# Another order for the half-chunks of a gated linear recurrence, with second copies of its temporaries

## The chip, the cores and the metric

The kernel runs on the eight cores of one Trainium2 chip, one sequence of the batch on each core, with no exchange between the cores. The metric is the device time in microseconds of the slowest core.

## The reference, cut to what matters

One layer of a streaming encoder: a norm with modulation, one input projection into five parts, a recurrent group (RG-LRU) beside an attention group, an output projection, and a gated MLP. The recurrent group is what the change touches:

```python
def rg_lru_group(xr, gr, conv_w, conv_b, wa, ba, wx, bx, lam):
    xc = causal_dwconv(xr, conv_w, conv_b)                  # width 4
    xb = xc.reshape(bsz, seq, RNN_BLOCKS, RNN_BLOCK_W)
    r = sigmoid(einsum('bsnc,ncd->bsnd', xb, wa) + ba)
    i = sigmoid(einsum('bsnc,ncd->bsnd', xb, wx) + bx)
    log_a = RG_C * r * log_sigmoid(lam)
    a = exp(log_a)
    mult = sqrt(-expm1(2.0 * log_a))
    bterm = mult * (i * xc)
    h = scan over time of (h * a + bterm)
    return h * gelu(gr)
...
h = modulate(rmsnorm(x, norm1_g[l]), sh1, sc1)
xr, gr, q, k, v = split(h @ w_in[l])
y_rnn = rg_lru_group(xr, gr, ...)
y_att = chunk_attention_group(q, k, v, rel_bias[l])
```

SEQ is 2048, D_MODEL 1024, the recurrent width 512.

## The kernel before, in words

Features lie on the 128 partitions and time along the free axis, so the recurrence has four chunks of 128 features (`j`), each cut into two halves of 1024 time steps (`hf`): eight half-chunks. Every instruction goes through one helper, `sch.op`, which appends it to the list of its engine in the order of the program text. It adds the semaphore waits for the tiles (`Buf`) that the instruction reads and writes. Each engine runs its own list in order. So the order in which the text emits instructions is the order on each engine.

The input projection is cut into units. A unit is eight matmuls of 512 columns into one PSUM bank (`inproj_fm`, `inproj_v`), the banks 0 to 2 being taken in turn, and the reading out of that bank. For `xr`, q, k and v one instruction reads it, on ACT and on DVE in turn; for `gr` the GELU needs ACT, DVE, ACT and DVE one after another, with two buffers `gt`. The 16 units of `xr` come first. The other 64 (16 of `gr`, 16 of q, 16 of k, 16 of v) come from the generator `inproj_rest`, which goes on with eight pieces of the modulation (`mod_piece`, each with a piece of `ada_w`) and then the attention.

The recurrence comes from a second generator, `rglru_all`, which calls `rglru_chunk` for each `j`. A half-chunk is, in order: convolution (one ACT instruction, then three on DVE, the last of which writes `t_xcb`); gate matmuls (two with `wabd` into banks 4 and 5, two with `wxbd` into 6 and 7) with two tanh and two exp on ACT; `C` on DVE, a sqrt on ACT, a product, the scan and a copy of the carry on DVE; the product into `gg` on DVE. Its four `yield`s divide it in this way. `t_acc`, `t_xcb`, `t_A`, `t_C` and `t_D` have one copy each, `t_B` has two. A loop draws one step of the recurrence and then two of the other generator:

```python
        while not (da and db):
            if not da:
                try:
                    next(ga)
...
                for _ in range(2):
                    try:
                        next(gb)
```

The weights of the projections and of the modulation (1 MB pieces) pass through a ring `wring` of three slots. `piece_slot` issues the load of the piece two ahead, on POOL's queue; it waits until the matmuls that read its slot are done. The functions `sqrt` and tanh/exp lie in different tables of ACT, and a table load is put in where they alternate.

Of the kernel before, what the change touches and what calls it, by code (L numbers as in the profile page):

```python
# [5 lines left out]
F32 = mybir.dt.float32  # L6
BF16 = mybir.dt.bfloat16
ALU = mybir.AluOpType
AF = mybir.ActivationFunctionType

S = 2048
D = 1024
# [94 lines left out]
def build_program(debug=False, stop_at=None):  # L107
    nc = bass.Bass("TRN2", target_bir_lowering=False)
    sch = Sched()

    def din(name, shape):
        return nc.dram_tensor(name, list(shape), F32, kind="ExternalInput").ap()
# [9 lines left out]
    cw = din("cw", [128, 16])  # L122
    cb = din("cb", [128, 4])
# [28 lines left out]
    def alloc(name, shape, dt, at=None):  # L152
        nbytes = int(np.prod(shape[1:])) * (4 if dt == F32 else 2)
        if at is None:
            at = off[0]
            off[0] += (nbytes + 31) // 32 * 32
            assert off[0] <= SB_END, (name, off[0])
        return nc.alloc_sbuf_tensor_at(name, list(shape), dt, offset=at)
# [5 lines left out]
    def pslot(name, n):  # L164
        PC[name] = (pc[0], n)
        pc[0] += n
        assert pc[0] <= 576
        return prm[:, PC[name][0]:PC[name][0] + n]
# [9 lines left out]
    p_cw = pslot("cw", 16)  # L178
    p_cb = pslot("cb", 4)
    p_ba = pslot("ba", 4)  # L180
    p_bx = pslot("bx", 4)
    p_lam = pslot("lam", 4)
    p_cl = pslot("cl", 4)
    p_cl2 = pslot("cl2", 4)
# [3 lines left out]
    p_carry = pslot("carry", 4)  # L188
# [3 lines left out]
    b_prm = {k: Buf("prm_" + k) for k in PC}  # L192
# [6 lines left out]
    wabd = alloc("wabd", [128, 512], BF16)  # L199
    wxbd = alloc("wxbd", [128, 512], BF16)  # L200
    b_wabd, b_wxbd = Buf("wabd"), Buf("wxbd")
# [7 lines left out]
    xrp = alloc("xrp", [128, 4, 2056], BF16, at=XR0)  # L209
    gg = alloc("gg", [128, 4, 2048], BF16, at=XR0 + 16448)  # L210
# [5 lines left out]
    b_xr = [Buf("xr%d" % i) for i in range(4)]  # L216
    b_gg = [Buf("gg%d" % i) for i in range(4)]
# [7 lines left out]
    b_v = [Buf("v%d" % i) for i in range(16)]  # L225
    TMP0 = off[0]
    t_acc = alloc("t_acc", [128, 1024], F32)
    t_xcb = alloc("t_xcb", [128, 1024], BF16)
    t_A = alloc("t_A", [128, 1024], F32)
    t_B = [alloc("t_B%d" % i, [128, 1024], F32) for i in range(2)]  # L230
    t_C = alloc("t_C", [128, 1024], F32)
    t_D = alloc("t_D", [128, 1024], F32)
    b_acc, b_xcb, b_A, b_C, b_D = Buf("acc"), Buf("xcb"), Buf("A"), Buf("C"), Buf("D")
    b_B = [Buf("B0"), Buf("B1")]
    rstd = alloc("rstd", [128, 2048], F32, at=TMP0)
    sqb = [alloc("sqb%d" % i, [128, 2048], BF16, at=TMP0 + 8192 + 4096 * i) for i in range(2)]
    b_rstd = Buf("rstd")
    b_sq = [Buf("sq0"), Buf("sq1")]
# [5 lines left out]
    b_et = [Buf("et0"), Buf("et1")]  # L244
    gt = [alloc("gt%d" % i, [128, 512], F32) for i in range(2)]
    b_gt = [Buf("gt0"), Buf("gt1")]
    rden = alloc("rden", [128, 512], F32)
    b_rden = Buf("rden")
    STAGEA_END = off[0]

    off[0] = STAGE0
# [25 lines left out]
    psum = nc.alloc_psum_tensor("psum", [128, 4096], F32)  # L277
    b_bank = [Buf("bank%d" % i) for i in range(8)]

    def bank(i, n=512, c0=0):  # L280
        return psum[:, i * 512 + c0:i * 512 + c0 + n]
# [7 lines left out]
    def act(out, in_, func, reads, writes, bias=None, scale=None):  # L289
        kw = {}  # L290
        if bias is not None:
            kw["bias"] = bias
        if scale is not None:
            kw["scale"] = scale
        return sch.op("act", lambda h, o=out, i=in_, f=func, kw=kw: h.activation(o, i, f, **kw), reads=reads, writes=writes)  # L295

    def tt(eng, out, a, b, op, reads, writes):
        return sch.op(eng, lambda h, o=out, a=a, b=b, op=op: h.tensor_tensor(o, a, b, op), reads=reads, writes=writes)  # L298
# [7 lines left out]
    def stt(eng, out, a, s, b, op0, op1, reads, writes):  # L306
        return sch.op(eng, lambda h, o=out, a=a, s=s, b=b, op0=op0, op1=op1: h.scalar_tensor_tensor(o, a, s, b, op0, op1),  # L307
                      reads=reads, writes=writes)

    def mm_group(mms, reads, writes):  # L310
        def fn(h, mms=mms):
            ins = None
            for (o, l, r, st, sp_) in mms:
                ins = h.matmul(o, l, r, start=st, stop=sp_)  # L314
            return ins
        return sch.op("pe", fn, reads=reads, writes=writes)
# [17 lines left out]
    def _chk(name):  # L334
        if stop_at == name:
            raise _Stop()

    try:
# [100 lines left out]

        _chk('p1')  # L440
        sch.alias(b_xr + b_gg + b_q + b_k, b_x)
        sch.alias([b_acc, b_xcb, b_A, b_C, b_D] + b_B, b_sq + [b_rstd] + b_et)
        for j in range(4):
            sch.op("dve", lambda h, j=j: h.memset(xrp[:, j, 0:8], 0.0), writes=[b_xr[j]])

# [60 lines left out]
                    inproj_fm(piece, mc, t)  # L506

        _chk('p2a')
        def rglru_chunk(j):
            for hf in range(2):  # L510
                c0 = hf * 1024
                act(t_acc[:], xrp[:, j, 8 + c0:8 + c0 + 1024], AF.Identity, [b_xr[j], b_prm["cw"], b_prm["cb"]], [b_acc],
                    bias=p_cb[:, j:j + 1], scale=p_cw[:, j * 4 + 3:j * 4 + 4])
                for k in range(3):
                    src = xrp[:, j, 5 + k + c0:5 + k + c0 + 1024]
                    if k < 2:
                        stt("dve", t_acc[:], src, p_cw[:, j * 4 + k:j * 4 + k + 1], t_acc[:], ALU.mult, ALU.add,
                            [b_xr[j], b_prm["cw"], b_acc], [b_acc])
                    else:
                        stt("dve", t_xcb[:], src, p_cw[:, j * 4 + k:j * 4 + k + 1], t_acc[:], ALU.mult, ALU.add,  # L520
                            [b_xr[j], b_prm["cw"], b_acc], [b_xcb])
                yield
                mm_group([(bank(4 + t), wabd[:, j * 128:(j + 1) * 128], t_xcb[:, t * 512:(t + 1) * 512], True, True) for t in range(2)],
                         [b_wabd, b_xcb], [b_bank[4], b_bank[5]])
                mm_group([(bank(6 + t), wxbd[:, j * 128:(j + 1) * 128], t_xcb[:, t * 512:(t + 1) * 512], True, True) for t in range(2)],
                         [b_wxbd, b_xcb], [b_bank[6], b_bank[7]])
                act(t_A[:], psum[:, 2048:3072], AF.Tanh, [b_bank[4], b_bank[5], b_prm["ba"]], [b_A], bias=p_ba[:, j:j + 1], scale=0.5)
                act(t_C[:], psum[:, 3072:4096], AF.Tanh, [b_bank[6], b_bank[7], b_prm["bx"]], [b_C], bias=p_bx[:, j:j + 1], scale=0.5)
                act(t_B[hf][:], t_A[:], AF.Exp, [b_A, b_prm["cl2"]], [b_B[hf]], bias=p_cl2[:, j:j + 1], scale=p_cl2[:, j:j + 1])
                act(t_A[:], t_A[:], AF.Exp, [b_A, b_prm["cl"]], [b_A], bias=p_cl[:, j:j + 1], scale=p_cl[:, j:j + 1])  # L530
                yield
                stt("dve", t_C[:], t_C[:], 1.0, t_xcb[:], ALU.add, ALU.mult, [b_C, b_xcb], [b_C])
                act(t_B[hf][:], t_B[hf][:], AF.Sqrt, [b_B[hf]], [b_B[hf]], bias=1.0 / 16, scale=-1.0 / 16)
                tt("dve", t_C[:], t_C[:], t_B[hf][:], ALU.mult, [b_C, b_B[hf]], [b_C])
                sch.op("dve", lambda h, j=j: h.tensor_tensor_scan(t_D[:], t_A[:], t_C[:], p_carry[:, j:j + 1], ALU.mult, ALU.add),  # L535
                       reads=[b_A, b_C, b_prm["carry"]], writes=[b_D])
                sch.op("dve", lambda h, j=j: h.tensor_copy(p_carry[:, j:j + 1], t_D[:, 1023:1024]), reads=[b_D], writes=[b_prm["carry"]])
                yield
                tt("dve", gg[:, j, c0:c0 + 1024], gg[:, j, c0:c0 + 1024], t_D[:], ALU.mult, [b_gg[j], b_D], [b_gg[j]])
                yield  # L540

        TR = {0: (0, 1), 1: (0, 3), 2: (0, 5), 3: (0, 7), 4: (0, 7), 5: (2, 7), 6: (4, 7), 7: (6, 7)}
        pi = [0]
# [66 lines left out]
        def inproj_rest():  # L610
# [15 lines left out]
                mod_piece(i)  # L626
                yield
            yield from attention()

        def rglru_all():  # L630
            for j in range(4):
                yield from rglru_chunk(j)

        ga, gb = rglru_all(), inproj_rest()
        da = db = False
        while not (da and db):
# [195 lines left out]
        for hf in range(2):  # L832
            h2h = h2b[hf]
            bh2 = b_h2[hf]
            for f in range(NFC):
                for part in range(2):
# [7 lines left out]
                    for t in range(2):  # L844
                        for kc in range(8):
# [16 lines left out]
                           reads=[b_halo[1 - hf]], writes=[bhz[0]])  # L862
# [146 lines left out]
```

How the kernel before makes its waits and increments, by code:

```python
            def body(h, ops=ops, e=e):  # L920
                for waits, fn, dma in ops:
                    for s_, c_ in waits:
                        h.wait_ge(sems[s_], c_)
                    if fn is None:
                        continue
                    ins = fn(h)
                    if dma is not None:
                        ins.then_inc(sems[dma], 16)
                    else:
                        ins.then_inc(sems[e], 1)
```

## Time and profile before

| what | value |
|---|---|
| median of 3 runs | 1191.86 us (1187.67 to 1192.16) |
| the profiled execution | 1191.06 us |
| its span, core 5 (the slowest of eight, 1169.0 to 1189.5) | 1189.5 us |
| busy share of the span: PE, DVE, ACT, POOL | 72%, 51%, 40%, 25% |
| mean granted TensorE clock of core 5 | 0.901 |
| first convolution of the recurrence to the end of the v projection | 132.84 to 322.41 us |
| then, until the attention starts | 322.41 to 370.88 us |

PE is TensorE's matmuls, DVE is VectorE, ACT is ScalarE, POOL is GpSimd. Times in the views count from the start of the span. The time of a run is that of the slowest core; the profiled execution's own time is 1.6 us above its span. PEclk is the granted clock as a share of 2.4 GHz: 1.00 is the upper level, 0.50 is 1.2 GHz. Matmuls overlap, so the time from start to start is the useful one for them; the ends are modelled.

### The profile page before, as it was taken

Reading aid. Unit: us, or ns where it says so; the run is one execution under the profiler, and the core shown is the slowest. Engines: PE = TensorE matmul, PEld = TensorE weight load, DVE = VectorE, ACT = ScalarE, POOL = GpSimd, SP = SyncE. Lnnn points to the kernel's source line nnn. Section 1 sums busy time; section 2 is a strip of 40 time slices with the busy share of each in tenths; the row PEclk is TensorE's granted clock in tenths of the full one; section 3 lists DMA queues with packets and bytes.
Section 4 is the critical chain, followed back from the end, with each engine's and each line's share of the span. In section 5 each row is a group of like instructions: output and inputs, shape, how many; then the busy total and the mean of one; then the engine's idle time right before and its main releaser. Section 6 shows DMA issues by size and latency. Waiting matters only on the chain.

```text
span 1189.5 us, 13303 instructions; the slowest of 8 cores (1169.0 to 1189.5 us)
## 1 busy us (share of the span) xinstructions
PE 859.5 (72%) x4416; PEld 360.7 (30%) x4416; DVE 610.1 (51%) x740; ACT 472.0 (40%) x658; POOL 294.3 (25%) x231
## 2 busy tenths in 40 slices
PE   0034855877715999889349999978999976675993
PEld 0012321333311333334013334433444432332440
DVE  0015365565601444522349999845338879494113
ACT  1055445646402555612255545531136555331003
POOL 1000000000010000000206676542235567274210
PEclk9986968999955999999669999989999999787997
DMA  9980221122099000000957888859967768923863
GB/s 167 261 116 1 37 44 19 17 36 36 4 153 128 1 1 1 1 1 1 177 79 98 110 102 89 82 58 134 112 57 75 75 111 145 179 29 32 76 63 141
DMA packets 168434, 90.69 MB, mean 76 GB/s; under 512 B 140336, under 2 KB 161200, under 8 KB 167344
## 3 DMA queue, kind: packets, MB, share of 16 engines
q0 software_dynamic: 158576, 56.14, 44.3%
q1 hardware_dynamic: 9792, 33.71, 9.7%
q8 instruction: 37, 0.61, 0.2%
q14 instruction: 29, 0.24, 0.1%
HBM read 137.58 MB, written 8.39 MB: 123 GB/s over the span
## 4 chain that ended last, share of the span: by engine, by line
PE 47%; DVE 20%; DMA 15%; ACT 9%; issue 6%; POOL 1%; DVEq 1%; ACTq 0%; SPq 0%; POOLq 0%
PE psum L314 47%; DVE cacc L307 10%; DMA wring<-ada_w 7%; DMA dring<-w_down 3%; DMA x2h<-xT 2%; DMA uring<-w_up 2%; DVE t_acc L307 2%; DMA wabd<-wa_bd 2%; DVE t_D L535 2%; ACT pbuf L295 1%; DVE xfull L307 1%; ACT L295 1%; ACT cacc L295 1%; DVE gt L307 1%; ACT rstd L295 1%
## 5 line engine op out<-in xcount | busy, mean ns | idle before, releaser
L314 PE MATMUL psum<-h2h,uring 128*128 128x512 bf16 x1408 | 318.6, 387 | 57.2 <-DVE cacc L307 26.4
L307 DVE SCALAR_TENSOR_TENSOR cacc<-psum,prm,cacc 128x1022 f32<-128x1022 f32 x176 | 225.4, 1281 | 56.1 <-ACT cacc L295 39.2
L314 PEld LDWEIGHTS psum<-h2h,uring 128*128 128x128 bf16 x1408 | 138.0, 99 | 236.5 <-issue 82.6
L314 PE MATMUL psum<-hy,wring 128*128 128x512 bf16 x640 | 159.1, 402 | 52.2 <-ACT hy L295 24.8
L314 PE MATMUL psum<-gbuf,dring 128*128 128x512 bf16 x704 | 158.7, 388 | 27.1 <-POOL gbuf L298 20.4
L287 POOL DMA_DIRECT2D uring<-w_up x88 | 80.3, 914 | 273.9 <-issue 204.4
L298 POOL TENSOR_TENSOR gbuf<-cacc,cacc 128x1024 bf16<-128x1024 f32 x44 | 103.6, 2354 | 117.2 <-DVE prm L861 91.6
L314 PEld LDWEIGHTS psum<-hy,wring 128*128 128x128 bf16 x640 | 64.6, 103 | 141.3 <-issue 77.2
L295 ACT ACTIVATE cacc<-psum,prm 128x1024 f32<-128x1024 f32 x88 | 105.9, 1203 | 0.0
L314 PEld LDWEIGHTS psum<-gbuf,dring 128*128 128x128 bf16 x704 | 69.7, 100 | 116.1 <-issue 38.1
L295 ACT ACTIVATE pbuf<-psum 128x1024 bf16<-128x1024 f32 (+1 forms) x112 | 77.2, 703 | 55.5 <-PE psum L314 54.1
L307 DVE SCALAR_TENSOR_TENSOR cacc<-prm,cacc 128x2 f32<-128x2 f32 x176 | 91.2, 518 | 9.2
L592 DVE RECIPROCAL rden<-psum 128x512 f32<-128x512 f32 x16 | 53.7, 3358 | 73.5 <-PE psum L314 73.5
L314 PE MATMUL psum<-c_bf,wring 128*128 128x1 bf16 x384 | 11.8, 165 | 101.7 <-DMA wring<-ada_w 98.8
L307 DVE SCALAR_TENSOR_TENSOR x2h<-psum,prm,x2h 128x512 f32<-128x512 f32 x32 | 24.0, 751 | 117.0 <-PE psum L314 117.0
L295 ACT ACTIVATE cacc<-cacc 128x1024 f32<-128x1024 f32 x44 | 46.5, 1057 | 87.2 <-DVE cacc L307 53.4
L295 ACT ACTIVATE prm<-psum 128x2 f32<-128x2 f32 x176 | 21.6, 168 | 125.0 <-PE psum L314 111.4
L295 ACT ACT_TABLE_LOAD x25 | 32.1, 1283 | 89.2 <-PE psum L314 71.8
L287 POOL DMA_DIRECT2D dring<-w_down x48 | 41.5, 878 | 104.8 <-PE psum L314 104.8
L295 ACT ACTIVATE sq<-x2h 128x1024 bf16<-128x1024 f32 x24 | 24.6, 1048 | 103.9 <-PE psum L314 58.4
L314 PE MATMUL psum<-Etab,ident_bf 128*128 128x512 bf16 (+1 forms) x224 | 52.5, 318 | 0.0
L298 DVE TENSOR_TENSOR prm<-psum,prm 128x4 f32<-128x4 f32 x12 | 1.9, 162 | 88.9 <-PE psum L314 88.9
(87 smaller groups left out, 814.2 us busy)
## 6 DMA issues: line engine op xcount, KB each, us to landing
uring<-w_up POOLq DMA_DIRECT2D x88, 256.0 KB, 5.3
wring<-ada_w POOLq DMA_DIRECT2D x12, 1024.0 KB, 18.8
xfull<-xT SPq DMA_DIRECT2D x8, 1024.0 KB, 16.4
x2h<-xT SPq DMA_DIRECT2D x16, 512.0 KB, 9.4
dring<-w_down POOLq DMA_DIRECT2D x32, 256.0 KB, 5.9
ntmp<-xT SPq DMA_DIRECT2D x16, 512.0 KB, 5.2
outT<-x2h SPq DMA_DIRECT2D x16, 512.0 KB, 3.2
wring<-w_in POOLq DMA_DIRECT2D x5, 1024.0 KB, 17.6
```

The source lines that it names most:

```text
L287: return sch.op("pool", lambda h, o=out, i=in_: h.dma_start(out=o, in_=i), reads=reads, writes=writes, dma=sem)
L295: return sch.op("act", lambda h, o=out, i=in_, f=func, kw=kw: h.activation(o, i, f, **kw), reads=reads, writes=writes)
L298: return sch.op(eng, lambda h, o=out, a=a, b=b, op=op: h.tensor_tensor(o, a, b, op), reads=reads, writes=writes)
L307: return sch.op(eng, lambda h, o=out, a=a, s=s, b=b, op0=op0, op1=op1: h.scalar_tensor_tensor(o, a, s, b, op0, op1), reads=reads, writes=w ...
L314: ins = h.matmul(o, l, r, start=st, stop=sp_)
L535: sch.op("dve", lambda h, j=j: h.tensor_tensor_scan(t_D[:], t_A[:], t_C[:], p_carry[:, j:j + 1], ALU.mult, ALU.add), reads=[b_A, b_C, b_pr ...
L592: sch.op("dve", lambda h, db_=db_: h.reciprocal(rden[:], bank(db_)), reads=[b_bank[db_]], writes=[b_rden])
```

## The change

The generator is rewritten over the eight half-chunks `i` (`j, hf = i // 2, i % 2`), in three functions. `rg_s1` holds the convolution and the gate matmuls, `rg_s2` the two tanh and two exp, `rg_s3` everything from `C` to the product into `gg`. `rglru_all` emits s1(0), s2(0), and then for i = 1 to 7 s1(i), s3(i-1), s2(i), and s3(7) at the end, with one `yield` after each call: 24 steps in place of 32. The loop that draws from the two generators is as before. `t_xcb`, `t_A`, `t_C` and `t_D` get a second copy (14,336 bytes of each partition), chosen by `i % 2`; `t_acc` keeps one.

```diff
-        def rglru_chunk(j):
-            for hf in range(2):
...
-                yield
-                mm_group([(bank(4 + t), wabd[:, j * 128:(j + 1) * 128], t_xcb[:, t * 512:(t + 1) * 512], True, True) for t in range(2)],
...
+        def rg_s1(i):
+            j, hf = i // 2, i % 2
+            c0 = hf * 1024
+            xcb = t_xcb2[i % 2]
+            bx_ = b_xcb2[i % 2]
+            act(t_acc[:], xrp[:, j, 8 + c0:8 + c0 + 1024], AF.Identity, [b_xr[j], b_prm["cw"], b_prm["cb"]], [b_acc],
+                bias=p_cb[:, j:j + 1], scale=p_cw[:, j * 4 + 3:j * 4 + 4])
+            for k in range(3):
...
+                    stt("dve", xcb[:], src, p_cw[:, j * 4 + k:j * 4 + k + 1], t_acc[:], ALU.mult, ALU.add,
+                        [b_xr[j], b_prm["cw"], b_acc], [bx_])
+            mm_group([(bank(4 + t), wabd[:, j * 128:(j + 1) * 128], xcb[:, t * 512:(t + 1) * 512], True, True) for t in range(2)],
+                     [b_wabd, bx_], [b_bank[4], b_bank[5]])
+            mm_group([(bank(6 + t), wxbd[:, j * 128:(j + 1) * 128], xcb[:, t * 512:(t + 1) * 512], True, True) for t in range(2)],
+                     [b_wxbd, bx_], [b_bank[6], b_bank[7]])
+
+        def rg_s2(i):
...
+            act(A[:], psum[:, 2048:3072], AF.Tanh, [b_bank[4], b_bank[5], b_prm["ba"]], [bA], bias=p_ba[:, j:j + 1], scale=0.5)
+            act(C[:], psum[:, 3072:4096], AF.Tanh, [b_bank[6], b_bank[7], b_prm["bx"]], [bC], bias=p_bx[:, j:j + 1], scale=0.5)
+            act(t_B[hf][:], A[:], AF.Exp, [bA, b_prm["cl2"]], [b_B[hf]], bias=p_cl2[:, j:j + 1], scale=p_cl2[:, j:j + 1])
+            act(A[:], A[:], AF.Exp, [bA, b_prm["cl"]], [bA], bias=p_cl[:, j:j + 1], scale=p_cl[:, j:j + 1])
+
+        def rg_s3(i):
...
+            stt("dve", C[:], C[:], 1.0, xcb[:], ALU.add, ALU.mult, [bC, bx_], [bC])
+            act(t_B[hf][:], t_B[hf][:], AF.Sqrt, [b_B[hf]], [b_B[hf]], bias=1.0 / 16, scale=-1.0 / 16)
+            tt("dve", C[:], C[:], t_B[hf][:], ALU.mult, [bC, b_B[hf]], [bC])
+            sch.op("dve", lambda h, j=j, Dd=Dd, A=A, C=C: h.tensor_tensor_scan(Dd[:], A[:], C[:], p_carry[:, j:j + 1], ALU.mult, ALU.add),
+                   reads=[bA, bC, b_prm["carry"]], writes=[bD])
...
+            tt("dve", gg[:, j, c0:c0 + 1024], gg[:, j, c0:c0 + 1024], Dd[:], ALU.mult, [b_gg[j], bD], [b_gg[j]])
+
+        def rglru_all():
+            rg_s1(0)
+            yield
+            rg_s2(0)
+            yield
+            for i in range(1, 8):
+                rg_s1(i)
+                yield
+                rg_s3(i - 1)
+                yield
+                rg_s2(i)
+                yield
+            rg_s3(7)
+            yield
...
-        def rglru_all():
-            for j in range(4):
-                yield from rglru_chunk(j)
```

## Rows read from the trace of the kernel before

**Rows 1.** Busy time by stretch; columns as in the first line, x the instructions.

```profile
core 5: us, PE busy (x) PEld busy (x) DVE busy (x) ACT busy (x) POOL busy (x), PEclk, DMA share, GB/s
132.84:203.48 70.64, 43.65 (x156) 16.25 (x153) 40.54 (x48) 37.49 (x50) 3.18 (x4) 0.81 0.23 34
...
322.41:370.88 48.47, 7.80 (x258) 7.39 (x257) 4.47 (x12) 0.00 (x0) 7.00 (x8) 0.54 1.05 140
...
243.71:264.12 20.41, 15.27 (x70) 6.50 (x69) 12.44 (x13) 11.40 (x14) 0.00 (x0) 1.00 0.39 52
...
174.43:176.09 1.66, 1.66 (x5) 0.55 (x6) 0.83 (x2) 1.11 (x2) 0.00 (x0) 0.50 0.00 0
```

**Rows 2.** Waits of 132 to 323 us (total, times, longest), then one grouped line.

```profile
ACT L295 <- PE psum L314: 19.9, 5, 4.1
...
PE psum L314 <- DVE t_xcb L307: 17.7, 7, 4.8
...
L295 ACT ACT_TABLE_LOAD x16 | 20.5, 1283 | 32.3 <-PE psum L314 19.9 <-DVE gt L307 12.2
```

**Rows 3.** Timeline of POOL, around the end of the v projection.

```profile
323.18 1.75 POOL L287 DMA_DIRECT2D wring<-ada_w  x2 [39.53 <-PE psum L314]
```

**Rows 4.** Timeline of PE: start, us, instruction, idle time before it and releaser.

```profile
138.99 0.59 PE L314 MATMUL psum<-t_xcb,wabd 128*128 128x512 bf16 x2 [1.56 <-DVE t_xcb L307]
...
150.99 6.08 PE L314 MATMUL psum<-hy,wring 128*128 128x512 bf16 x16 [4.65 <-DVE gg L307]
...
174.43 1.01 PE L314 MATMUL psum<-t_xcb,wabd 128*128 128x512 bf16 x2 [4.75 <-DVE t_xcb L307]
...
176.09 7.24 PE L314 MATMUL psum<-hy,wring 128*128 128x512 bf16 x24
...
196.91 5.32 PE L314 MATMUL psum<-hy,wring 128*128 128x512 bf16 x16 [7.59 <-DVE gg L307]
...
249.26 0.59 PE L314 MATMUL psum<-t_xcb,wabd 128*128 128x512 bf16 x2 [2.32 <-DVE t_xcb L307]
...
250.12 5.34 PE L314 MATMUL psum<-hy,wring 128*128 128x512 bf16 x24
...
322.41 0.94 PE L314 MATMUL psum<-c_bf,wring 128*128 128x1 bf16 x32
```

**Rows 5.** Timeline of DVE, recurrence steps in the q/k part.

```profile
216.69 1.22 DVE L307 SCALAR_TENSOR_TENSOR t_C<-t_C,t_xcb 128x1024 f32<-128x1024 f32 x1
218.01 1.23 DVE L298 TENSOR_TENSOR t_C<-t_C,t_B 128x1024 f32<-128x1024 f32 x1
...
221.97 0.69 DVE L302 TENSOR_SCALAR qs<-psum 128x512 bf16<-128x512 f32 x1
222.58 1.21 DVE L298 TENSOR_TENSOR gg<-gg,t_D 128x1024 bf16<-128x1024 bf16 x1
223.71 0.68 DVE L302 TENSOR_SCALAR qs<-psum 128x512 bf16<-128x512 f32 x1
...
245.05 2.67 DVE L307 SCALAR_TENSOR_TENSOR t_acc<-xrp,prm,t_acc 128x1024 f32<-128x1024 bf16 x2 [0.24 <-ACT t_acc L295]
```

**Rows 6.** Timeline of ACT, one q/k period.

```profile
243.71 1.23 ACT L295 ACTIVATE t_acc<-xrp,prm 128x1024 f32<-128x1024 bf16 x1
...
249.93 1.28 ACT L295 ACT_TABLE_LOAD   x1 [4.02 <-PE psum L314]
...
255.71 0.58 ACT L295 ACTIVATE ks<-psum 128x512 bf16<-128x512 f32 x1
256.31 1.28 ACT L295 ACT_TABLE_LOAD   x1
...
258.56 0.58 ACT L295 ACTIVATE ks<-psum 128x512 bf16<-128x512 f32 x1
```

**Rows 7.** Timeline of ACT, the GELU part.

```profile
132.84 1.23 ACT L295 ACTIVATE t_acc<-xrp,prm 128x1024 f32<-128x1024 bf16 x1
...
182.09 0.58 ACT L295 ACTIVATE gt<-psum 128x512 f32<-128x512 f32 x1
...
186.45 1.28 ACT L295 ACT_TABLE_LOAD   x1
...
195.88 0.58 ACT L295 ACTIVATE gt<-psum 128x512 f32<-128x512 f32 x1
```

More of the change, by code:

```diff
@@ L227, in build_program @@
     t_acc = alloc("t_acc", [128, 1024], F32)
-    t_xcb = alloc("t_xcb", [128, 1024], BF16)
-    t_A = alloc("t_A", [128, 1024], F32)
+    t_xcb0 = alloc("t_xcb", [128, 1024], BF16)
+    t_A0 = alloc("t_A", [128, 1024], F32)
     t_B = [alloc("t_B%d" % i, [128, 1024], F32) for i in range(2)]
-    t_C = alloc("t_C", [128, 1024], F32)
-    t_D = alloc("t_D", [128, 1024], F32)
-    b_acc, b_xcb, b_A, b_C, b_D = Buf("acc"), Buf("xcb"), Buf("A"), Buf("C"), Buf("D")
+    t_C0 = alloc("t_C", [128, 1024], F32)
+    t_D0 = alloc("t_D", [128, 1024], F32)
+    b_acc = Buf("acc")
     b_B = [Buf("B0"), Buf("B1")]
+    b_xcb2 = [Buf("xcb0"), Buf("xcb1")]
+    b_A2 = [Buf("A0"), Buf("A1")]
+    b_C2 = [Buf("C0"), Buf("C1")]
+    b_D2 = [Buf("D0"), Buf("D1")]
     rstd = alloc("rstd", [128, 2048], F32, at=TMP0)
@@ L248, in build_program @@
     b_rden = Buf("rden")
+    t_xcb2 = [t_xcb0, alloc("t_xcb1", [128, 1024], BF16)]
+    t_A2 = [t_A0, alloc("t_A1", [128, 1024], F32)]
+    t_C2 = [t_C0, alloc("t_C1", [128, 1024], F32)]
+    t_D2 = [t_D0, alloc("t_D1", [128, 1024], F32)]
     STAGEA_END = off[0]
@@ L441, in build_program @@
         sch.alias(b_xr + b_gg + b_q + b_k, b_x)
-        sch.alias([b_acc, b_xcb, b_A, b_C, b_D] + b_B, b_sq + [b_rstd] + b_et)
+        sch.alias([b_acc, b_xcb2[0], b_A2[0], b_C2[0], b_D2[0]] + b_B, b_sq + [b_rstd] + b_et)
         for j in range(4):
@@ L508, in build_program @@
         _chk('p2a')
-        def rglru_chunk(j):
-            for hf in range(2):
[L511 to L521, printed above, removed]
-                yield
-                mm_group([(bank(4 + t), wabd[:, j * 128:(j + 1) * 128], t_xcb[:, t * 512:(t + 1) * 512], True, True) for t in range(2)],
[L524 to L530, printed above, removed]
-                yield
[L532 to L537, printed above, removed]
@@ new lines, in rg_s1 @@
+        def rg_s1(i):
[6 more added lines that the diff above has]
+            for k in range(3):
+                src = xrp[:, j, 5 + k + c0:5 + k + c0 + 1024]
+                if k < 2:
+                    stt("dve", t_acc[:], src, p_cw[:, j * 4 + k:j * 4 + k + 1], t_acc[:], ALU.mult, ALU.add,
+                        [b_xr[j], b_prm["cw"], b_acc], [b_acc])
+                else:
+                    stt("dve", xcb[:], src, p_cw[:, j * 4 + k:j * 4 + k + 1], t_acc[:], ALU.mult, ALU.add,
[4 more added lines that the diff above has]
+                     [b_wxbd, bx_], [b_bank[6], b_bank[7]])
@@ new lines, in rg_s2 @@
+        def rg_s2(i):
+            j, hf = i // 2, i % 2
+            A, C = t_A2[i % 2], t_C2[i % 2]
+            bA, bC = b_A2[i % 2], b_C2[i % 2]
+            act(A[:], psum[:, 2048:3072], AF.Tanh, [b_bank[4], b_bank[5], b_prm["ba"]], [bA], bias=p_ba[:, j:j + 1], scale=0.5)
+            act(C[:], psum[:, 3072:4096], AF.Tanh, [b_bank[6], b_bank[7], b_prm["bx"]], [bC], bias=p_bx[:, j:j + 1], scale=0.5)
+            act(t_B[hf][:], A[:], AF.Exp, [bA, b_prm["cl2"]], [b_B[hf]], bias=p_cl2[:, j:j + 1], scale=p_cl2[:, j:j + 1])
+            act(A[:], A[:], AF.Exp, [bA, b_prm["cl"]], [bA], bias=p_cl[:, j:j + 1], scale=p_cl[:, j:j + 1])
@@ new lines, in rg_s3 @@
+        def rg_s3(i):
+            j, hf = i // 2, i % 2
+            c0 = hf * 1024
+            xcb, A, C, Dd = t_xcb2[i % 2], t_A2[i % 2], t_C2[i % 2], t_D2[i % 2]
+            bx_, bA, bC, bD = b_xcb2[i % 2], b_A2[i % 2], b_C2[i % 2], b_D2[i % 2]
+            stt("dve", C[:], C[:], 1.0, xcb[:], ALU.add, ALU.mult, [bC, bx_], [bC])
[3 more added lines that the diff above has]
+                   reads=[bA, bC, b_prm["carry"]], writes=[bD])
+            sch.op("dve", lambda h, j=j, Dd=Dd: h.tensor_copy(p_carry[:, j:j + 1], Dd[:, 1023:1024]), reads=[bD], writes=[b_prm["carry"]])
+            tt("dve", gg[:, j, c0:c0 + 1024], gg[:, j, c0:c0 + 1024], Dd[:], ALU.mult, [b_gg[j], bD], [b_gg[j]])
@@ L538, in rglru_chunk @@
+        def rglru_all():
[5 more added lines that the diff above has]
+                rg_s1(i)
+                yield
+                rg_s3(i - 1)
+                yield
+                rg_s2(i)
                 yield
-                tt("dve", gg[:, j, c0:c0 + 1024], gg[:, j, c0:c0 + 1024], t_D[:], ALU.mult, [b_gg[j], b_D], [b_gg[j]])
-                yield
+            rg_s3(7)
+            yield
         TR = {0: (0, 1), 1: (0, 3), 2: (0, 5), 3: (0, 7), 4: (0, 7), 5: (2, 7), 6: (4, 7), 7: (6, 7)}
```

## Prediction

> **What bounds the stage now.** The first view to read is the busy time by stretch. The change touches only the stretch from the first convolution of the recurrence (132.84 us) to the end of the v projection (322.41). In its first part, 132.84 to 203.48, where the GELU units run, PE is busy 43.65 of 70.64 us, DVE 40.54 and ACT 37.49; in the q/k part one period of a half-chunk (243.71 to 264.12) has PE busy 15.27 of 20.41 us, DVE 12.44, ACT 11.40 [rows 1]. No engine is full: a chain that passes between engines sets the pace. The waits say where it passes. PE waited 17.7 us in seven waits for the convolved tile t_xcb, and ACT 19.9 us in five for the gate matmuls (the table load ahead of the tanh waits for them) [rows 2]. No row there has an engine waiting for t_A, t_C, t_D or t_xcb to come free; the waits are for data. So a second copy of these tiles, by itself, removes no wait that shows.
>
> After the v projection comes a stretch of 48.47 us in which PE is busy 7.80 us and waits for the pieces of ada_w [rows 1]. Their loads are issued at 323.18, right after the v matmuls end, because the ring slot is the v weights' [rows 3]. A later end of the v projection therefore moves all behind it by the same amount.
>
> **What the change does to the order.** Every engine runs its list in order, so I write out the three lists. Before, a half-chunk had four steps (convolution; gate matmuls and four activations; C, sqrt, product, scan; final product), with two projection units after each: 32 steps, 64 units. The gate matmuls had two units ahead of them on PE while the convolution ran. After, there are 24 steps for the same eight half-chunks, so 48 units (GELU, q, k) carry all of the recurrence, the 16 v units stand alone, and one period is three steps with six units, a to f. Per period:
>
> - PE: gate matmuls(i), a, b, c, d, e, f.
> - ACT: convolution(i), evacuate a, sqrt(i-1), evacuate c, two tanh and two exp(i), evacuate e.
> - DVE: three convolution steps(i), evacuate b, C(i-1), product, scan, copy, gg product, evacuate d and f.
>
> The gate matmuls now stand directly behind their own convolution. PE can't start a until t_xcb(i) is there; ACT holds evacuate a, and behind it sqrt(i-1) and the tanh; DVE holds evacuate b, and behind it C(i-1). What the pipelining took from half-chunk i-1 to fill the gap is queued behind units that the gap delays. That is the wait that the change adds.
>
> The instruction counts don't change, the 16 table loads of this stretch [rows 2] included, as each half-chunk still goes to sqrt and back. The second buffers cost SBUF only; no DMA is added or moved among others.
>
> **The price of a q/k period.** Start-to-start times from the rows:
>
> - first convolution step on DVE to the gate matmuls: 245.05 to 249.26, 4.21 [rows 4, 5];
> - gate matmuls 0.86 (249.26 to 250.12) and unit a, a third of 5.34, 1.78: 2.64 at full rate [rows 4];
> - b and c, 3.56. Under them evacuation of a (0.60) and load plus sqrt (2.25, 256.31 to 258.56) are done [rows 6]; the cover is 0.5 us;
> - handover from PE to ACT, taken as 0.2 (an estimate: the one row here has the load at 249.93, 0.08 after the modelled end of the first gate pair [rows 4, 6]; the other two handovers, ACT to DVE and DVE to PE, are inside 1.34 and 4.21), and evacuation of c, 0.60;
> - load, two tanh, two exp: 249.93 to 255.71, 5.78 [rows 6];
> - evacuation of e 0.60, convolution to the next DVE step 1.34 (243.71 to 245.05) [rows 5, 6].
>
> The sum is 18.93. DVE's own list ends earlier (below), so ACT's return closes the period.
>
> Then the clock. PE's idle time per period is from the end of f to the next gate matmuls, some 7 us. After idle times of 4.65, 4.75 and 7.59 us the granted clock was at the half level: 0.50 from 174.43 to 176.09, where four gate matmuls took 1.66 us in place of 0.86 [rows 1, 4]. Against full rate the three bursts lost 6.08 - 3.56 = 2.52; 0.80 + 7.24 - 5.34 = 2.70; 5.32 - 3.56 = 1.76 us [rows 4]; mean 2.33. Nearly all falls on the gate matmuls and a, which are on the chain, and I put it on all eight starts of gate matmuls. With it the period is 18.93 + 2.33 = 21.26 for six units, against 20.41 for eight before. By the Trainium skill, "TensorE: Matmul & The Clock Gate", section "HAM oscillation — how this bites in real kernels", a loop whose bursts each follow a wait pays the half rate in every turn. By that rule, the trace agrees: each of the three bursts began so. Without it the sum is the rival "full rate" below.
>
> ACT's table loads are on this chain. The row has load and sqrt together 2.25 us from start to next start [rows 6]. "ScalarE: Activation LUTs" (the Trainium skill), section "What ACT_TABLE_LOAD costs", gives about 2.66 us for each switch with its drain; by that a q/k period would be some 1.4 us longer. The measured 2.25 for both decides.
>
> **The GELU part.** Here each unit's chain ACT, DVE, ACT is serial: two units take 182.09 to 186.45, 4.36 [rows 7].
>
> - Steps 1 and 2: 132.84 to the gate matmuls as before, 6.15 [rows 4, 7]; matmuls and first unit 2.64 + 2.33, handover 0.2; two units 4.36, table load 1.28, activations 5.78 - 1.28 = 4.50, two units 4.36. Sum 25.8: second convolution at 158.7.
> - A period: 1.34 + 4.21 + 4.97 + 0.2, two units 4.36, the sqrt stretch 186.45 to 195.88, 9.43, plus the gg product 1.13, now in the same step [rows 5, 7], one more unit 2.18, activations 4.50, two units 4.36: 36.7.
>
> Two periods end at 232.0, where the kernel before is at 203.48 with the same 16 units done: 28.5 later. It has more of the recurrence behind it, but that pays back only 16 bare v units.
>
> **The end.** Five q/k periods follow; the last one's DVE convolution starts at 232.0 + 1.34 + 4 x 21.26 = 318.4. From there: b ends at 4.21 + 4.97 + 1.78 = 10.96, evacuated by 11.8 (0.2 + 0.61); C to gg of half-chunk 6, 5.28 + 1.13 = 6.41 [rows 5], to 18.2; d and f to 19.4. The last sqrt on ACT is done at 19.3 (evacuation of e: 21.26 - 1.34 - 0.60) + 0.6 + 2.25 = 22.2, so the last product starts there, scan and copy behind it end 3.96 later, gg 1.13 after [rows 5], and the evacuation of the last k unit at 27.9. Two v units are through by then; 14 more at 1.78 give 24.9. The v projection ends at 318.4 + 52.8 = 371.2, against 322.41 [rows 4]: 49 us later. PE has no long idle time in this tail, so v is at full rate.
>
> Prediction: 1191.06 (the profiled execution; span 1189.5 on core 5; the median of the runs, 1191.86, is 0.8 above it) + 49 = 1240.
>
> **The rivals.**
>
> - Full rate: no gate burst falls to the half level. Eight times 2.33 off: +30, 1221. Against it: every idle time over 4.6 us shown was followed by half rate. Chance 0.12.
> - Half rate through c in the q/k periods: +0.31 on gate matmuls and a, 3.56 on b and c; 19.4 in five periods and 1 in the GELU part: 1260. For it: a period has less PE work than before, 12 us in 21. Against it: no burst of the rows lost more than 2.70 us. Chance 0.10.
> - Faster, as double-buffering is meant: PE finds t_xcb ready. It decides at the place of the gate matmuls: the convolution takes 1.34 + 4.21 = 5.55 us, and PE must still have that much work in front of them. Then q/k and v would run at PE's 15.27 per half-chunk in place of 20.41: six times 5.1 off, 1160. Two units in front (3.56) left a wait before; now there are none, and no wait for a free tile shows that a second copy could end. Chance 0.07. "Trainium Kernel Development and Optimization" (the Trainium skill), section "Best Practices", advises double-buffering.
> - No change, by two ways: the waits for ada_w swallow the delay (40 of 48 us are idle on PE there; but their loads wait for the v matmuls [rows 3]), or the order is indifferent as the temporaries are: 1188 to 1196. Chance 0.06 together.
>
> My forecast has 0.65. The range reaches from the full-rate case to short of the half-rate one, 1220 to 1256; the handovers taken as 0.2 (some 14 in the chain, 0.1 each way) move it by 1 to 2. About 0.5% (6 us) is what this measurement tells from no change. Faster 0.07, within 0.06, slower 0.87.
>
> **What would show it.** In the profile after: PE's wait for t_xcb grows from 2.5 to about 7 us each in the q/k part; ACT's idle time lies ahead of evacuate a; the gate matmuls take 1.66 us there; starts of the convolution are 21 us apart in q/k, 36 to 37 in GELU; v runs 16 units in about 30 us; the number of table loads stays. Wrong would be the forecast if gate matmuls start within 3 us of the end of f, or if the v end moves and the attention's start does not.

## The result, and the profile after

The change makes the kernel slower: 1231.72 us against 1192.41 us (medians of ten runs each), ratio 1.0328 with a 95% interval of 1.0291 to 1.0365. Runs in which the cores of one die show a lower granted clock and take longer, one of each ten here, are left out of this ratio and of those below. The profiled execution took 1233.25 us, its slowest core (4) has a span of 1231.7 us; the one before had 1191.06 and 1189.5.

Busy time by stretch after, cut at the same events as in [rows 1] and [rows 4]: first convolution to the one behind the last GELU unit, on to the end of the last half-chunk's activations, on to the end of the v projection, on to the attention; then one q/k period, and the gate matmuls of the last half-chunk.

```profile
core 4: us, PE busy (x) PEld busy (x) DVE busy (x) ACT busy (x) POOL busy (x), PEclk, DMA share, GB/s
131.98:228.68 96.70, 42.05 (x144) 15.57 (x143) 44.57 (x51) 43.23 (x56) 3.18 (x4) 0.71 0.24 29
228.68:331.36 102.68, 65.87 (x259) 27.70 (x266) 60.90 (x71) 54.67 (x56) 0.87 (x1) 0.82 0.14 18
331.36:365.56 34.20, 31.64 (x139) 13.96 (x140) 12.03 (x14) 7.60 (x11) 0.87 (x1) 0.95 0.27 32
365.56:414.07 48.51, 7.78 (x258) 7.37 (x257) 1.83 (x8) 0.00 (x0) 7.00 (x8) 0.56 1.06 141
249.20:269.70 20.50, 13.11 (x51) 5.43 (x52) 11.83 (x11) 10.92 (x12) 0.00 (x0) 0.83 0.00 1
316.39:318.05 1.66, 1.66 (x5) 0.56 (x5) 0.00 (x0) 0.00 (x0) 0.00 (x0) 0.50 0.00 0
```

The stage from the first convolution to the end of the v projection takes 365.56 - 131.98 = 233.6 us, against 189.6 before: 44.0 more. The 48.51 us behind it, with the waits for ada_w, are the 48.47 of [rows 1] again: nothing of the delay is swallowed. Before this stage and behind it these two executions differ by 1.8 us the other way, which leaves 42.2; the medians differ by 39.3.

The waits of that stage (total, times, longest), against [rows 2], and one more line of the kernel before:

```profile
PE psum L322 <- DVE t_xcb L315: 59.9, 7, 13.5
...
ACT qs L303 <- PE psum L322: 28.3, 6, 9.0
...
PE psum L322 <- DVE Etab L639: 12.1, 1, 12.1
ACT L303 <- DVE gt L315: 11.8, 3, 5.4
```

```profile
PE psum L314 <- DVE Etab L607: 4.8, 1, 4.8
```

PE's waits for t_xcb are 59.9 us, where they were 17.7; with the one put down to an Etab memset that stands behind the convolution on DVE they are 72.0, and 22.5 before by the same sum. ACT's wait for the gate matmuls ahead of the tanh, 19.9 us in five times before, is gone: the only waits of a table load left are for DVE. In its place ACT waits for the projection unit in front, six times and up to 9.0 us in the q units alone.

One q/k period after, on PE, then ACT (with the starts of three earlier convolutions), then DVE; to be read against [rows 4], [rows 6] and [rows 5]:

```profile
162.80 1.01 PE L322 MATMUL psum<-t_xcb,wabd 128*128 128x512 bf16 x2 [13.46 <-DVE t_xcb L315]
...
254.75 1.01 PE L322 MATMUL psum<-t_xcb,wabd 128*128 128x512 bf16 x2 [7.33 <-DVE t_xcb L315]
255.55 1.06 PE L322 MATMUL psum<-t_xcb,wxbd 128*128 128x512 bf16 x2
256.41 11.51 PE L322 MATMUL psum<-hy,wring 128*128 128x512 bf16 x47
```

```profile
157.24 1.22 ACT L303 ACTIVATE t_acc<-xrp,prm 128x1024 f32<-128x1024 bf16 x1
...
192.50 1.23 ACT L303 ACTIVATE t_acc<-xrp,prm 128x1024 f32<-128x1024 bf16 x1
...
228.68 1.23 ACT L303 ACTIVATE t_acc<-xrp,prm 128x1024 f32<-128x1024 bf16 x1
...
249.20 1.23 ACT L303 ACTIVATE t_acc<-xrp,prm 128x1024 f32<-128x1024 bf16 x1
259.38 0.60 ACT L303 ACTIVATE qs<-psum 128x512 bf16<-128x512 f32 x1 [8.94 <-PE psum L322]
259.99 1.28 ACT L303 ACT_TABLE_LOAD   x1
261.28 1.06 ACT L303 ACTIVATE t_B<-t_B 128x1024 f32<-128x1024 f32 x1
262.83 0.60 ACT L303 ACTIVATE qs<-psum 128x512 bf16<-128x512 f32 x1 [0.49 <-PE psum L322]
263.44 1.28 ACT L303 ACT_TABLE_LOAD   x1
...
269.22 0.58 ACT L303 ACTIVATE qs<-psum 128x512 bf16<-128x512 f32 x1
269.70 1.23 ACT L303 ACTIVATE t_acc<-xrp,prm 128x1024 f32<-128x1024 bf16 x1
```

```profile
250.53 2.67 DVE L315 SCALAR_TENSOR_TENSOR t_acc<-xrp,prm,t_acc 128x1024 f32<-128x1024 bf16 x2 [0.37 <-ACT t_acc L303]
...
261.12 0.69 DVE L310 TENSOR_SCALAR qs<-psum 128x512 bf16<-128x512 f32 x1 [6.51 <-PE psum L322]
...
266.90 1.22 DVE L306 TENSOR_TENSOR gg<-gg,t_D 128x1024 bf16<-128x1024 bf16 x1
...
269.97 0.69 DVE L310 TENSOR_SCALAR qs<-psum 128x512 bf16<-128x512 f32 x1 [1.26 <-ACT qs L303]
```

The reader is to see one chain. ACT's convolution at 249.20 releases DVE at 250.53; PE waits 7.33 us, until 254.75; its gate matmuls take 1.66 us up to 256.41 (0.86 in [rows 4]); ACT sits 8.94 us until unit a can be read at 259.38; then load, sqrt, unit c, load, tanh and exp, unit e, and the next convolution at 269.70. DVE has its share of half-chunk i-1 done with 1.26 us to spare. The period is 20.5 us for six units, where it was 20.41 for eight. In the GELU part PE waits 13.46 us, and the convolutions at 157.24, 192.50 and 228.68 are 35.3 and 36.2 us apart.

### The profile page after: what moved, and what is told of

Its sections match the earlier page's. It is cut to its first block, busy times and chain, and to the rows that moved or that the text cites. A ratio compares the mean times of both kernels' runs of the same rounds, so it can differ in the third digit from the quotient of the medians.

```text
span 1231.7 us, 13191 instructions; the slowest of 8 cores (1219.0 to 1231.7 us)
## 1 busy us (share of the span) xinstructions
PE 855.0 (69%) x4338; PEld 363.7 (30%) x4416; DVE 609.6 (49%) x740; ACT 472.8 (38%) x658; POOL 294.3 (24%) x231
## 4 chain that ended last, share of the span: by engine, by line
PE 49%; DVE 17%; DMA 14%; ACT 10%; issue 7%; POOL 1%; DVEq 0%; ACTq 0%; SPq 0%; POOLq 0%
PE psum L322 49%; DVE cacc L315 9%; DMA wring<-ada_w 7%; DMA uring<-w_up 2%; DMA x2h<-xT 2%; DVE t_acc L315 2%; DMA dring<-w_down 2%; DMA wabd<-wa_bd 2%; ACT pbuf L303 1%; DVE xfull L315 1%; ACT L303 1%; ACT t_B L303 1%; ACT gt L303 1%; ACT cacc L303 1%; DVE gt L315 1%
## 5 line engine op out<-in xcount | busy, mean ns | idle before, releaser
L322 PE MATMUL psum<-t_xcb,wabd 128*128 128x512 bf16 x15 | 7.7, 611 | 72.0 <-DVE t_xcb L315 59.9
L295 POOL DMA_DIRECT2D wring<-ada_w x12 | 10.7, 892 | 163.8 <-PE psum L322 162.4
## 6 DMA issues: line engine op xcount, KB each, us to landing
xfull<-xT SPq DMA_DIRECT2D x8, 1024.0 KB, 15.5
wring<-w_in POOLq DMA_DIRECT2D x5, 1024.0 KB, 17.9
```

The costliest lines, as they stand in the source:

```text
L295: return sch.op("pool", lambda h, o=out, i=in_: h.dma_start(out=o, in_=i), reads=reads, writes=writes, dma=sem)
```

## The experiments

Theory A is the prediction's: the cost comes from the place of the gate matmuls directly behind their own convolution, with the half clock level as a smaller part. Each run was compared with executions of the kernel before taken beside it; ratios are to that, with the 95% interval. Times in us that are turned into ratios below are set against 1192.

**Gate matmuls one step later, else as changed (e1_gates_later).**

```diff
+        def rg_mm(i):
+            j = i // 2
+            xcb = t_xcb2[i % 2]
+            bx_ = b_xcb2[i % 2]
             mm_group([(bank(4 + t), wabd[:, j * 128:(j + 1) * 128], xcb[:, t * 512:(t + 1) * 512], True, True) for t in range(2)],
...
             rg_s1(0)
             yield
+            rg_mm(0)
             rg_s2(0)
             yield
...
                 rg_s1(i)
                 yield
+                rg_mm(i)
                 rg_s3(i - 1)
```

> The changed kernel, but the gate matmuls of a half-chunk are emitted one step later, with two projection units between the convolution and them; still 24 steps, 48 units beside the recurrence and 16 bare v units. Theory A (the cost is the place of the gate matmuls directly behind their own convolution): a q/k period falls from 20.5 to about 15.4 us (first convolution step to gate matmuls 4.2 and the matmuls 0.9, unit c 1.8, handover 0.2, evacuation 0.6, activations 5.8, evacuation 0.6, convolution 1.3), the GELU part loses some 6 us per half-chunk; together some 40 us less than the changed kernel, 1185 to 1200 us, the kernel before again. Rival B (the cost is that the recurrence is pressed into 48 units and v left bare): still slower than before by more than 20 us, over 1212.

Measured: 1.0134 (1.0058 to 1.0209), between the two: theory A's top (1200, a ratio of 1.007) is below it, B's price (over 1212, a ratio over 1.017) above, and the interval reaches both. Two units moved in front of the gate matmuls take back some 60% of the loss by these values, between a third and four fifths by the ends of the interval. The waits, then the busy time of two q/k periods and of the last 14 v units:

```profile
PE psum L322 <- DVE t_xcb L315: 15.5, 7, 3.1
```

```profile
core 3: us, PE busy (x) PEld busy (x) DVE busy (x) ACT busy (x) POOL busy (x), PEclk, DMA share, GB/s
...
228.03:243.86 15.83, 14.24 (x56) 5.74 (x54) 11.74 (x11) 10.93 (x12) 0.00 (x0) 0.81 0.00 1
243.86:260.83 16.97, 14.95 (x53) 5.81 (x52) 11.83 (x11) 10.93 (x12) 0.87 (x1) 0.75 0.16 22
303.91:333.30 29.39, 29.39 (x112) 12.18 (x113) 4.61 (x7) 4.19 (x7) 0.00 (x0) 0.81 0.16 23
```

PE's waits for t_xcb are down from 59.9 to 15.5 us. The periods are 15.8 and 17.0 us against the 15.4 expected, and the granted clock is 0.81 and 0.75 in them, where the kernel before has 1.00 [rows 1]. At 1.00 the expected period is there, on another core of the same execution:

```profile
core 1: us, PE busy (x) PEld busy (x) DVE busy (x) ACT busy (x) POOL busy (x), PEclk, DMA share, GB/s
225.98:241.23 15.25, 13.18 (x60) 5.59 (x59) 11.74 (x11) 10.91 (x12) 0.00 (x0) 1.00 0.00 1
```

The bare v units too run at 0.81 on core 3, as on core 1: 14 of them in 29.4 us, 2.1 each in place of 1.78; on core 5 they take 25.9 us. So the clock is a part of what is left over the kernel before, but not all: the stage takes 201.3 us on core 3 and still 198.2 and 198.1 on cores 1 and 5, against 189.6. Where these last 8.5 us come from was not tried by itself, and rival B is not excluded for them.

**The old order with only that place changed (e2_old_joined).** The `yield` between convolution and gate matmuls moves behind the gate matmuls:

```diff
-                yield
                 mm_group([(bank(4 + t), wabd[:, j * 128:(j + 1) * 128], t_xcb[:, t * 512:(t + 1) * 512], True, True) for t in range(2)],
...
                          [b_wxbd, b_xcb], [b_bank[6], b_bank[7]])
+                yield
```

> The kernel before with one edit: the gate matmuls are emitted in the convolution's step, two units earlier; 32 steps, 64 units, single copies, everything else as before. Theory A: each q/k and v period grows from 20.4 to about 25 us (gate matmuls and the first unit behind them stand on the chain, at half rate), the GELU part by some 9 us; 1215 to 1232 us, most of what the whole change costs. Rival B (compression): no change, 1187 to 1198.

Measured: 1.0368 (1.0327 to 1.0409), 1230.36 us. This one edit, without pipelining, second copies or fewer steps, costs as much as the whole change. The stage, one q/k period (gate matmuls to gate matmuls), and PE's wait over the stage:

```profile
core 4: us, PE busy (x) PEld busy (x) DVE busy (x) ACT busy (x) POOL busy (x), PEclk, DMA share, GB/s
130.50:361.68 231.18, 158.61 (x550) 61.09 (x548) 115.88 (x135) 104.85 (x121) 4.94 (x6) 0.74 0.18 24
266.91:292.62 25.71, 20.15 (x68) 7.80 (x69) 12.61 (x12) 11.40 (x12) 0.00 (x0) 0.71 0.22 31
```

```profile
PE psum L314 <- DVE t_xcb L307: 44.5, 7, 8.6
```

The period is 25.7 us (25 expected), with PE's clock at 0.71, and PE waits 44.5 us for t_xcb over the stage of 231.2. Rival B gives no change here, and falls as an explanation of the whole.

**Second copies only, in the old order (e3_second_copies).** `t_xcb`, `t_A`, `t_C` and `t_D` are chosen by `hf`; nothing else differs.

```diff
                 c0 = hf * 1024
+                t_xcb, t_A, t_C, t_D = t_xcb2[hf], t_A2[hf], t_C2[hf], t_D2[hf]
+                b_xcb, b_A, b_C, b_D = b_xcb2[hf], b_A2[hf], b_C2[hf], b_D2[hf]
```

> The kernel before with the second copies of t_xcb, t_A, t_C and t_D alone, used in turn by the two halves; order, steps and units as before. Theory A: no wait in the kernel before is for a free copy, so no change, ratio 0.995 to 1.005. Rival F (the copies themselves change the time, by their place in SBUF or by earlier starts): outside of that.

Measured: 1.0023 (0.9997 to 1.0049): no change. PE's waits for t_xcb are 17.5 us in seven, ACT's for the gate matmuls 19.9 in five, as before [rows 2]: the copies removed no wait.

**One copy of t_A, t_C and t_D in the new order (e5_one_copy).**

```diff
-    b_A2 = [Buf("A0"), Buf("A1")]
...
+    b_A2 = [Buf("A0")] * 2
...
-    t_A2 = [t_A0, alloc("t_A1", [128, 1024], F32)]
...
+    t_A2 = [t_A0, t_A0]
```

> The changed kernel with one copy each of t_A, t_C and t_D (t_xcb keeps two, which this order needs). Theory A: in the q/k part the scan of half-chunk i-1 ends 16.3 us after the period's first convolution step, and the first tanh of i starts at 14.2, so the tanh now waits some 2 us for t_A: period 20.5 to 22.6, five times, about 10 us more than the changed kernel, ratio to the kernel before 1.036 to 1.046. Rival F: no change against the changed kernel, 1.029 to 1.036: the copies do nothing in this order either.

Measured: 1.0504 (1.0466 to 1.0542), more than either theory gave. ACT in one period, convolution to convolution:

```profile
252.38 1.23 ACT L303 ACTIVATE t_acc<-xrp,prm 128x1024 f32<-128x1024 bf16 x1
...
269.95 1.28 ACT L303 ACT_TABLE_LOAD   x1 [3.38 <-DVE t_D L554]
...
276.20 1.23 ACT L303 ACTIVATE t_acc<-xrp,prm 128x1024 f32<-128x1024 bf16 x1
```

The table load in front of the tanh now waits 3.38 us for the scan of the half-chunk before (the expectation had the tanh wait, not the load ahead of it; the load stands 1.3 us earlier in the list, so it waits that much longer), and the period is 23.8 us. Five times 3.3 makes 16.5 of the 21 us over the changed kernel; the stage on the profiled core is 15.9 us longer, and the rest is not explained. So in this order the copies are needed; they hide a wait that the order itself makes.

**Filler matmuls in front of the gate matmuls (e4_filler, e7_zero_filler).** To keep PE at work through its wait:

```diff
+            nfill = (16, 44, 44, 44, 24, 24, 24, 24)[i]
+            mm_group([(bank(3), ones_bf[:], hy[:, 0, 0:512], True, True) for _ in range(nfill)],
+                     [b_ones, b_h[0]], [b_bank[3]])
             mm_group([(bank(4 + t), wabd[:, j * 128:(j + 1) * 128], xcb[:, t * 512:(t + 1) * 512], True, True) for t in range(2)],
```

The second run has a tile of zeros for both operands.

> The changed kernel with filler matmuls (16 to 44 of 128x512 into a bank that nothing reads) in front of each gate group, so that PE works while it waits for t_xcb; nothing waits for them. Theory A with the clock as a part: gate matmuls and the first unit go at the upper level, a q/k period falls from 20.5 to about 18.8 us, in all eight starts 13 to 17 us less than the changed kernel: 1213 to 1220 us. Rival C (the clock is the whole cost): back to the kernel before, under 1200. Rival D (the clock costs nothing): no change against the changed kernel, 1225 to 1235.

> The changed kernel with the same filler as in the run with filler matmuls, but with weights and moving operand of zeros. That run had the granted clock at 0.81 through the q/k part, where the kernel before has 1.00. If that level comes from what the filler's data make the array do, zeros keep it at 1.00 while the bursts still start there: q/k period about 18.8 us, GELU period some 2 us less than the changed kernel's, together 13 to 17 us less than it, ratio to the kernel before 1.018 to 1.024. If it comes from PE being occupied alone, as the filler with data: 1.027 to 1.033.

Measured: 1.0301 (1.0249 to 1.0352) with data, which is no clear change against the changed kernel's 1.0328; 1.0263 (1.0229 to 1.0298) with zeros, some 8 us less, though the two intervals touch. Rival C (under 1200, a ratio under 1.007) is out in both. With data theory A's time is missed too (1213 to 1220, ratios of 1.018 to 1.024) and rival D's (1225 to 1235) holds the measured one; with zeros the measured ratio lies between the two ranges expected. The rows say more than the times. With data: a filler in the GELU part, and one q/k period:

```profile
core 7: us, PE busy (x) PEld busy (x) DVE busy (x) ACT busy (x) POOL busy (x), PEclk, DMA share, GB/s
...
146.67:156.30 9.63, 9.63 (x45) 4.21 (x43) 3.19 (x6) 7.18 (x9) 0.00 (x0) 1.00 1.00 134
...
245.26:265.28 20.02, 20.02 (x78) 8.18 (x77) 11.82 (x11) 10.92 (x13) 0.00 (x0) 0.81 0.00 1
```

So it is on cores 4 to 7. On cores 0 to 3 of the same execution, with the same data, the first q/k periods look like this:

```profile
core 1: us, PE busy (x) PEld busy (x) DVE busy (x) ACT busy (x) POOL busy (x), PEclk, DMA share, GB/s
229.79:248.50 18.71, 16.56 (x76) 7.33 (x77) 13.51 (x26) 10.92 (x11) 0.00 (x0) 1.00 0.00 0
```

With zeros: the end of one group of gate matmuls, and two q/k periods:

```profile
core 1: us, PE busy (x) PEld busy (x) DVE busy (x) ACT busy (x) POOL busy (x), PEclk, DMA share, GB/s
...
266.50:267.33 0.83, 0.83 (x4) 0.24 (x3) 0.00 (x0) 0.00 (x0) 0.00 (x0) 0.56 0.00 0
...
247.39:266.11 18.72, 16.56 (x76) 7.34 (x77) 11.83 (x11) 10.92 (x11) 0.00 (x0) 1.00 0.00 1
266.11:286.52 20.41, 18.25 (x77) 7.75 (x78) 11.83 (x11) 10.93 (x11) 0.87 (x1) 0.92 0.35 52
```

On cores 4 to 7 the data filler traded one loss for another: no burst starts at 0.50 in the q/k part, but all of it runs at 0.81, and the period is 20.0 us. With zeros, and with data on cores 0 to 3, the first two periods are at 1.00 and take 18.7 us, near the forecast's sum at full rate (18.93); from the next one on the clock falls to about half for some matmuls after a wait of 2.15 us, and the period is back at 20.4. So the half level costs 20.5 - 18.7 = 1.8 us of a q/k period. Over the stage only a part of it could be taken back by filling: 226.8 us on core 7 with data and 225.3 on core 1 with zeros are 7 to 8 us less than the changed kernel's 233.6, where 13 to 17 were expected.

**Four steps, two units behind each (e6_four_steps, e8_four_lean).** The functions of the change, but with the gate matmuls, split off as `rg_mm` as above, two steps behind their convolution and 64 units spread as before:

```diff
-            for i in range(1, 8):
+            for i in range(8):
                 rg_s1(i)
                 yield
-                rg_s3(i - 1)
+                if i > 0:
+                    rg_s3(i - 1)
+                yield
+                rg_mm(i)
                 yield
                 rg_s2(i)
```

The second run has one copy each of t_A, t_C and t_D.

> The new functions and second copies, but four steps per half-chunk with two units behind each: convolution(i); C to product(i-1); gate matmuls(i); activations(i). So 32 steps (and one at the end), 64 units, and four units between the convolution and its gate matmuls. Theory A: PE never waits for t_xcb in the q/k and v part, and a period there falls to PE's own 15.3 us against 20.4 before: 1158 to 1172 us, faster than both. Rival E (the chain from convolution over gates to the next convolution sets the period whatever the order): as before, 1187 to 1198.

> The four-step order (convolution(i); C to product(i-1); gate matmuls(i); activations(i), two units behind each) with one copy each of t_A, t_C and t_D; t_xcb keeps two. Theory A: the scan of i-1 is two steps ahead of the tanh of i, so no wait for a free tile; the same time as with all second copies, ratio to the kernel before 0.975 to 0.983. Rival F: the copies carry part of the gain there, 0.985 or more.

Measured: 0.9787 (0.9753 to 0.982), 1161.71 us, faster than both kernels; and 0.983 (0.9794 to 0.9867) with one copy, the same within the intervals. Theory A's ranges hold both, the second at its upper end; rival E falls. That one copy brings no wait, as theory A has it, is not so. In the lean run ACT's table loads ahead of the tanh wait for the scan of the half-chunk before:

```profile
ACT L303 <- DVE t_D L559: 6.5, 6, 2.0
```

So rival F is not out, only small: most of the gain doesn't need the copies, and its 0.985 lies within the interval. The slowest core and another, in the same 70 us of the q/k and v part of the first:

```profile
core 3: us, PE busy (x) PEld busy (x) DVE busy (x) ACT busy (x) POOL busy (x), PEclk, DMA share, GB/s
225.00:295.00 70.00, 69.85 (x266) 28.56 (x265) 46.88 (x46) 45.52 (x47) 1.75 (x2) 0.81 0.19 31
...
core 5: us, PE busy (x) PEld busy (x) DVE busy (x) ACT busy (x) POOL busy (x), PEclk, DMA share, GB/s
225.00:295.00 70.00, 61.28 (x282) 27.03 (x280) 51.99 (x53) 49.78 (x52) 1.75 (x2) 1.00 0.25 31
```

No wait for t_xcb is left in the stage. On core 3 PE is busy 69.85 of 70 us: it is the bound, but at a granted clock of 0.81, and a period takes 17.9 us. On core 5 the clock is at 1.00, PE has 61.28 of 70 us, and a period takes 16.6. The expected 15.3 was PE's work at 1.00 without any wait; neither core has it, so the time came into its range with a longer period than expected. What sets the 16.6 us on core 5, where no engine is full, is open.

## Why the prediction was right

- **What binds.** That no wait for a free tile shows, so that second copies alone bring nothing: shown by the run with copies only, 1.0023. In the new order they do end a wait (1.0504 without them), which the prediction doesn't speak of.
- **The added wait.** PE's wait of some 7 us in front of each q/k gate group was forecast and is 7.33 to 7.68; ACT's idle time lies ahead of unit a, as forecast. That the place of the gate matmuls is the cause is shown from both sides: put there alone it costs 3.7%, taken back it leaves 1.3% of 3.3% (0.6 to 2.1 by the interval), and put further off it gains 2.1%.
- **The q/k period.** Forecast 21.26, measured 20.5. The first convolution step to the gate matmuls is 4.22 (4.21), load to the end of the exp 5.78 (5.78), c behind a 3.45 (3.56). Two terms were too large: the loss at the half level (2.33 from three bursts of [rows 4]; here gate matmuls to the reading of a take 4.63 us, 254.75 to 259.38, 1.8 more than the 2.84 at full rate) and the step from unit e to the convolution (0.60; 0.48). The 1.4 us that the prediction names for a drain of the table load counts one of the two loads of a period; none shows here, as the sqrt starts 1.29 us behind its load of 1.28.
- **The GELU part.** First to fourth convolution 96.7 us, forecast 99.2: periods of 35.3 and 36.2 for 36.7.
- **The end.** From the last convolution to the end of v 54.7 us, forecast 54.1; v ran at the upper level, as forecast (0.98 from 342.93 us on), but for its first bare unit, at half behind a wait of 2.23 us.
- **The sum.** The stage was forecast 49 longer and is 44.0: 2.5 of the difference in the GELU part, 2.9 in four q/k periods, 0.6 back at the end. Of the other 3.3 us of the step from 1240 to 1231.72, 1.8 lie outside of the stage in the profiled pair, and 1.5 are what the profiled execution lies above the median.
- **The rivals.** "Full rate" is not what happened (0.50 in the gate groups), and the zero filler shows its period, 18.72. "Half rate through c" is not either: c comes 3.45 behind a. The swallowed delay: 48.51 against 48.47. The faster case needed PE to have 5.55 us of work in front of the gate matmuls; in the four-step run it has four units, and that run is the faster case, with some 25 us gained where the rival had 31, as its period is over the 15.27.

## What to carry to other kernels

With engines that run their lists in order, look first at what stands between a producer and its consumer on the consumer's engine; here that decided, and not the number of buffers. Count the work in front of the waiting instruction and compare it with the producer's latency. Here two units (3.6 us) against 5.5 us of convolution left a wait of 2 to 3 us, none left 7 to 13 us with everything behind it, and four left nothing. Buffers come second: take the copies that the chosen order waits for, and the waits by tile say which.

## What the runs showed of the hardware

A third level of the granted clock, 0.81, shows in the denser orders of this stage, on some cores. It is there in a q/k period on core 3 and the v units on all cores but 4 and 5 in the first experiment, through the q/k part with data fillers on cores 4 to 7, and through 70 us of the four-step kernel on cores 2 and 3, whose neighbours 0 and 1 have 0.98. Dense work on a core doesn't bring it by itself: 45 matmuls without a gap ran at 1.00 in the filler of 146.67 to 156.30. In the four-step kernel PE-bound work takes 17.9 us a period at 0.81, in place of 16.6 on core 5, and the stage 174.3 and 173.5 us on cores 3 and 2 against 166.8 and 167.1 on cores 0 and 1. It doesn't set the time alone: core 3 is the slowest of that execution (1167.6), core 2 the fastest (1147.5).

The Trainium skill, "TensorE: Matmul & The Clock Gate", section "Seeing it yourself", tells of such a level, 13/16 of the full clock, for a whole die under dense matmuls, and that zero operands don't bring it about. The trace agrees in the level. On the whole die the runs go both ways: cores 4 to 7 held it together with data fillers, but only two cores of four in the four-step run. On the zeros it doesn't decide: no core had it in the q/k part with zeros, but with data four of eight didn't either.

What stays open: why the clock fell to half in the zero-filler run after a wait of 2.15 us (266.11), where the period before it kept 1.00 behind one of 2.16 and the kernel before behind 2.32 [rows 4].
